# Who makes the weights' remainder in the first feed-forward loop: VectorE, or ScalarE with an accumulating DMA

## The chip, the cores and the metric

The kernel runs on one core of a Trainium2 chip. The metric is the device time of one execution in microseconds; lower is better. TensorE (PE in the profile) multiplies, VectorE (DVE), ScalarE (ACT) and GpSimd (POOL) work on tiles, SyncE (SP) starts most of the transfers, and sixteen DMA engines move the bytes.

## The reference

The reference computes two blocks on 512 tokens of width 1024. The change lies in the first step of the first block, a gated feed-forward layer with a hidden width of 2816:

```
def swiglu(x, w_gate, w_up, w_down):
    return (jax.nn.silu(x @ w_gate) * (x @ w_up)) @ w_down
...
h = h + 0.5 * swiglu(rms_norm(h, ffn1_norm[l]), ffn1_w_gate[l], ffn1_w_up[l], ffn1_w_down[l])
...
```

Attention, a second feed-forward layer, an mLSTM layer and a gated linear recurrence follow. All of it is in float32.

## The kernel before

**Products.** TensorE multiplies in the shorter format float32r. To keep float32 accuracy, each factor is split into a rounded part and a remainder (`w_hi`, `w_lo` for weights, `u_hi`, `u_lo` for activations), and each product is made of three matmuls: `w_hi` by `u_hi` (line 548), `w_hi` by `u_lo` (549), `w_lo` by `u_hi` (550). The activations lie transposed, 128 features by 512 tokens to a tile, so that each matmul moves 512 columns.

**The stream of weights.** The host cuts all weights into 315 units of 128 x 1024 floats (512 KB), in the order in which TensorE needs them. A unit holds eight 128 x 128 blocks, so that one unit takes 24 matmuls. Three buffers, `w_raw`, `w_hi` and `w_lo`, have two slots each; unit n uses slot n % 2. For each unit:

- SP loads `w_raw` (line 523). It waits until `lo_ready` says that the remainder of unit n - 2 is made, which is when `w_raw`'s slot is free.
- ACT writes `w_hi` (`split_raw`, line 1187) when the load has landed and TensorE has finished unit n - 2 (`unit_used`).
- DVE writes `w_lo = w_raw - w_hi` (`split_lo`, line 1784) and counts `lo_ready` up by one.
- TensorE waits for `lo_ready` to reach n + 1 (`unit_ready`), multiplies, and counts `unit_used` up.

So `lo_ready` counts units in order and is read by TensorE and by SP.

**The first feed-forward block** (`ffn` with `f == 0`). Units 0 to 43 are the columns of the gate and up weights in turn, 44 to 67 those of the down weights. For each of 22 hidden chunks TensorE makes a gate bank and an up bank; DVE scales them out of PSUM (`scaled`, line 1795), ACT takes silu of the gate (line 1256), DVE multiplies (line 1866), ACT writes `hid_hi` (line 1259) and DVE `hid_lo` (line 1788). A prologue handles the first chunks; then each engine has a loop over chunks 3 to 21, written as its own program. In chunk i of that loop ACT and DVE prepare units 2i + 2 and 2i + 3, that is units 8 to 45, 38 in all, while TensorE multiplies units 2i and 2i + 1.

**GpSimd** runs a straight program. Around this stage it holds `norm_sum(0)`, which adds up squares for the first norm, and `norm_sum(1)` (line 2607), which clears `sumsq` and adds up the squares that the down projection's loop brings later. Between the two it has nothing to do.

Of the kernel before, what the change touches and what calls it, by code (L numbers as in the profile page):

```python
# [20 lines left out]
F32 = mybir.dt.float32  # L21
F32R = mybir.dt.float32r
ACT = mybir.ActivationFunctionType
ALU = mybir.AluOpType
# [189 lines left out]
def build_program(nc, x_in, w_in, vec_in, bias_in, rope_in, maskb_in, ident_in, causal_in, out):  # L214
    ctx = ExitStack()
    with ctx:
        def sb(name, shape, dt=F32, scope=ctx):
            return scope.enter_context(nc.sbuf_tensor(name, shape, dt))

        def sem(name):  # L220
            return ctx.enter_context(nc.semaphore(name))
# [4 lines left out]
        ones = ones_r[:, :].bitcast(F32)  # L226
        ident = sb("ident", [P, P])
        eps = sb("eps", [P, 2])
        gg = sb("gg", [P, DC])
        x = sb("x", [P, DC, T])  # L230
        rstd = sb("rstd", [P, T])
# [134 lines left out]
        lo_ready = sem("lo_ready")  # L366
        unit_used = sem("unit_used")
        half_used = sem("half_used")
        bank_read = sem("bank_read")
        sq_ready = sem("sq_ready")  # L370
        sq_added = sem("sq_added")
# [806 lines left out]
        def _(act):  # L1178
# [3 lines left out]
            def split_raw(n):  # L1182

                act.wait_ge(raw_loaded[n.slot], (n.half() + 1).v(16))
                if n.i is not None or n.c >= 2:
                    act.wait_ge(unit_used, (n + (-1)).v())
                nc.scalar.activation(w_hi[:, n.slot, :], w_raw[:, n.slot, :], ACT.Copy).then_inc(hi_ready, 1)  # L1187
# [30 lines left out]
            def ffn(f, q, q_next, nu_next, gcol, u0, g0):  # L1218
                def gate_silu(i):
                    act.wait_ge(bank_read, g0 + 2 * i + 3)  # L1220
                    nc.scalar.activation(gate_act[:, :], gate[:, :], ACT.Silu).then_inc(gate_acted, 1)

                def hid_high(i):
                    act.wait_ge(hid_ready, f * F_CHUNKS + i + 1)
                    nc.scalar.activation(hid_hi[:, i:i + 1, :], hid[:, :].unsqueeze(1), ACT.Copy).then_inc(hid_hi_ready, 1)

                if f > 0:
                    sums_high(27)
                split_raw(Lin(u0 + 2))
                if f == 0:  # L1230
                    for m in range(3, 6):
                        norm_chunk(0, Lin(m), None, 0)
                    split_raw(Lin(u0 + 3))
                    for m in range(6, DC):
                        norm_chunk(0, Lin(m), None, 0)
                    split_raw(Lin(u0 + 4))
                norm_rms(q)
                act.preload_act_table(ACT.Silu)
                if f == 0:
                    split_raw(Lin(u0 + 5))  # L1240
                gate_silu(0)
                if f > 0:
                    split_raw(Lin(u0 + 3))
                hid_high(0)
                if f == 0:
                    split_raw(Lin(u0 + 6))
                    gate_silu(1)
                    hid_high(1)
                    gate_silu(2)
                    split_raw(Lin(u0 + 7))  # L1250
                    hid_high(2)
                with act.Fori(3 if f == 0 else 1, F_CHUNKS) as i:
                    n, g = Lin(u0, 2, i), Lin(g0, 2, i)
                    split_raw(n + 2)
                    act.wait_ge(bank_read, (g + 3).v())
                    nc.scalar.activation(gate_act[:, :], gate[:, :], ACT.Silu).then_inc(gate_acted, 1)  # L1256
                    split_raw(n + 3)
                    act.wait_ge(hid_ready, Lin(f * F_CHUNKS + 1, 1, i).v())
                    nc.scalar.activation(hid_hi[:, bass.ds(i, 1), :], hid[:, :].unsqueeze(1), ACT.Copy).then_inc(hid_hi_ready, 1)  # L1259
                with act.Fori(0, DC // 2) as i:  # L1260
                    for e in range(2):
                        n, g = Lin(u0 + 2 * F_CHUNKS + 3 * e, 6, i), Lin(g0 + 2 * F_CHUNKS + e, 2, i)
                        for part in range(3):
                            split_raw(n + part + 2)

                        act.wait_ge(bank_read, (g + 3).v())
                        if f == 0:
                            norm_chunk(q_next, Lin(e, 2, i), nu_next, gcol)
                        else:
                            double_chunk(Lin(e, 2, i))  # L1270
# [496 lines left out]
        def _(dve):  # L1767
# [13 lines left out]
            def split_lo(n):  # L1781

                dve.wait_ge(hi_ready, (n + 1).v())
                nc.vector.tensor_tensor(w_lo[:, n.slot, :], w_raw[:, n.slot, :], w_hi[:, n.slot, :].bitcast(F32), ALU.subtract)\  # L1784
                  .then_inc(lo_ready, 1)
# [32 lines left out]
            def ffn(f, q, nu_next, gcol, u0, g0, g_next=None):  # L1818
                def activated(i):
                    dve.wait_ge(gate_acted, f * F_CHUNKS + i + 1)  # L1820
                    nc.vector.tensor_tensor(hid[:, :], gate_act[:, :], up[:, :], ALU.mult).then_inc(hid_ready, 1)
                    dve.wait_ge(hid_hi_ready, f * F_CHUNKS + i + 1)
                    lo_part(hid_lo[:, i:i + 1, :], hid[:, :].unsqueeze(1), hid_hi[:, i:i + 1, :]).then_inc(hid_lo_ready, 1)

                def held(i, split, gate_ahead=False):
                    unit_done(Lin(u0 + 2 * i))
                    scaled(gate[:, :], None, HELD_BANKS[2 * i]).then_inc(bank_read, 1)
                    if split is not None:
                        split_lo(Lin(u0 + split))
                    unit_done(Lin(u0 + 2 * i + 1))  # L1830
                    scaled(up[:, :], None, HELD_BANKS[2 * i + 1]).then_inc(bank_read, 1)
                    if gate_ahead:
                        dve.wait_ge(gate_acted, f * F_CHUNKS + i + 1)
                        unit_done(Lin(u0 + 2 * i + 2))
                        scaled(gate[:, :], Lin(g0 + 2 * i + 2)).then_inc(bank_read, 1)
                    dve.wait_ge(bank_read, g0 + 2 * i + 4)
                    activated(i)

                if f > 0:
                    sums_low(2)  # L1840
                split_lo(Lin(u0 + 2))
                if f == 0:
                    split_lo(Lin(u0 + 3))
                    split_lo(Lin(u0 + 4))
                norm_rstd(q)
                if f == 0:
                    split_lo(Lin(u0 + 5))
                held(0, None if f == 0 else 3)
                if f == 0:
                    held(1, 6, gate_ahead=True)  # L1850
                    split_lo(Lin(u0 + 7))
                    unit_done(Lin(u0 + 5))
                    scaled(up[:, :], Lin(g0 + 5)).then_inc(bank_read, 1)
                    dve.wait_ge(bank_read, g0 + 8)
                    activated(2)
                with dve.Fori(3 if f == 0 else 1, F_CHUNKS) as i:
                    n, g = Lin(u0, 2, i), Lin(g0, 2, i)
                    split_lo(n + 2)
                    unit_done(n)
                    scaled(gate[:, :], g).then_inc(bank_read, 1)  # L1860
                    split_lo(n + 3)
                    unit_done(n + 1)
                    scaled(up[:, :], g + 1).then_inc(bank_read, 1)
                    dve.wait_ge(gate_acted, Lin(f * F_CHUNKS + 1, 1, i).v())
                    dve.wait_ge(bank_read, (g + 4).v())
                    nc.vector.tensor_tensor(hid[:, :], gate_act[:, :], up[:, :], ALU.mult).then_inc(hid_ready, 1)  # L1866
                    dve.wait_ge(hid_hi_ready, Lin(f * F_CHUNKS + 1, 1, i).v())
                    lo_part(hid_lo[:, bass.ds(i, 1), :], hid[:, :].unsqueeze(1), hid_hi[:, bass.ds(i, 1), :])\
                        .then_inc(hid_lo_ready, 1)
                with dve.Fori(0, DC // 2) as i:  # L1870
                    for e in range(2):
                        n, g = Lin(u0 + 2 * F_CHUNKS + 3 * e, 6, i), Lin(g0 + 2 * F_CHUNKS + e, 2, i)
                        for part in range(3):
                            split_lo(n + part + 2)
                        unit_done(n + 2)
                        add_to_x(Lin(e, 2, i), g, 0.5)
                        u_lo_chunk(nu_next, Lin(e, 2, i), gcol, g_next)
# [717 lines left out]
        def _(pool):  # L2595
# [12 lines left out]

            pool.dma_start(ident[:, :], ident_in).then_inc(ident_loaded, 16)
            norm_sum(0)  # L2610
            norm_sum(1)

            pool.wait_ge(stat_ready, 2)
# [282 lines left out]
```

## Time and profile before

| | |
|---|---|
| median of 2 runs | 1800.63 us (1800.59 to 1800.68) |
| span of the profiled execution, first to last instruction | 1798.8 us |
| TensorE busy in the span | 1790.1 us |
| VectorE busy | 1072.4 us |
| ScalarE busy | 775.2 us |
| GpSimd busy | 206.1 us |
| mean rate of the DMA engines | 99 GB/s |

The profile gives the profiled execution by its span alone; the runs' time lies 1.8 us above it. Busy times are sums over the whole program, whose stages differ, so the stage of the loop has to be read by itself. Matmuls overlap in the records: each lasts longer than the step to the next.

### The profile page before, as it was taken

The numbers are of one execution on the slowest core, as the hardware profiler recorded it, in microseconds if no ns is written. First come the engines' busy times: TensorE is split into PE (matmuls) and PEld (weight loads), VectorE is DVE, ScalarE is ACT, GpSimd is POOL, SyncE is SP. The second block draws the span as 40 slices with busy tenths as digits, with TensorE's granted clock in tenths as the row PEclk, the third lists the DMA queues.
The fourth block names the chain that finished last, engine by engine and source line by source line (L and its number), as shares of the span: only waits on it lengthen the run. The fifth ranks groups of instructions, "written<-read, shape, count | busy, mean of one in ns | idle before, by whom it ended". The sixth has DMA issues, their size and how long they took to land.

```text
span 1798.8 us, 22927 instructions
## 1 busy us (share of the span) xinstructions
PE 1790.1 (100%) x8322; PEld 1472.2 (82%) x8322; DVE 1072.4 (60%) x1339; ACT 775.2 (43%) x1103; POOL 206.1 (11%) x174
## 2 busy tenths in 40 slices
PE   9999999999999999999999999999999999999998
PEld 7888888888777788888888888888888888888887
DVE  6444443342778665444443348877577586868985
ACT  5333332223555544333333335454353454466673
POOL 3000000011000002000001110110201102213333
PEclk9999999999999999999999999999999999999999
DMA  4332333344321232332233323232222222233233
GB/s 157 99 99 93 94 105 105 105 145 131 110 77 60 70 95 94 97 101 93 93 99 106 107 93 105 89 99 94 83 94 87 93 85 80 85 106 106 94 129 117
DMA packets 51506, 178.63 MB, mean 99 GB/s; under 512 B 6168, under 2 KB 8344, under 8 KB 51440
## 3 DMA queue, kind: packets, MB, share of 16 engines
q1 hardware_dynamic: 48624, 169.10, 29.4%
q0 software_dynamic: 2384, 8.21, 1.5%
q8 instruction: 45, 0.74, 0.2%
q10 hardware_dynamic: 432, 0.40, 0.1%
q14 instruction: 21, 0.17, 0.0%
HBM read 173.48 MB, written 2.11 MB: 98 GB/s over the span
## 4 chain that ended last, share of the span: by engine, by line
PE 98%; DVE 1%; ACT 0%; DMA 0%; issue 0%; POOL 0%; ACTq 0%; DVEq 0%
PE banks L548 29%; PE banks L550 29%; PE banks L549 29%; PE banks L711 1%; PE banks L730 1%; PE banks L754 1%; PE banks L889 1%; PE banks L891 1%; PE banks L890 1%; PE banks L917 0%; PE banks L915 0%; PE banks L916 0%; PE banks L674 0%; PE banks L675 0%; PE banks L676 0%; PE banks L1101 0%
## 5 line engine op out<-in xcount | busy, mean ns | idle before, releaser
L1784 DVE TENSOR_TENSOR w_lo<-w_raw,w_hi 128x1024 fp32r<-128x1024 f32 x313 | 397.5, 1270 | 528.5 <-ACT w_hi L1187 527.6
L548 PE MATMUL banks<-u_hi,w_hi 128*128 128x512 f32 x1528 | 599.5, 392 | 0.8 <-DVE u_lo L1801 0.8
L550 PE MATMUL banks<-u_hi,w_lo 128*128 128x512 f32 x1528 | 595.0, 389 | 0.0
L549 PE MATMUL banks<-u_lo,w_hi 128*128 128x512 f32 x1528 | 594.6, 389 | 0.0
L1187 ACT ACTIVATE w_hi<-w_raw 128x1024 fp32r<-128x1024 f32 x313 | 331.4, 1059 | 512.5 <-PE banks L550 475.1
L548 PEld LDWEIGHTS banks<-u_hi,w_hi 128*128 128x128 f32 x1528 | 286.9, 188 | 61.6 <-issue 2.4
L550 PEld LDWEIGHTS banks<-u_hi,w_lo 128*128 128x128 f32 x1528 | 286.8, 188 | 60.5
L549 PEld LDWEIGHTS banks<-u_lo,w_hi 128*128 128x128 f32 x1528 | 287.0, 188 | 58.9 <-issue 0.5
L548 PE MATMUL banks<-hid_hi,w_hi 128*128 128x512 f32 x352 | 136.9, 389 | 0.0
L549 PE MATMUL banks<-hid_lo,w_hi 128*128 128x512 f32 x352 | 136.9, 389 | 0.0
L550 PE MATMUL banks<-hid_hi,w_lo 128*128 128x512 f32 x352 | 136.9, 389 | 0.0
L2607 POOL TENSOR_TENSOR sumsq<-sumsq,sq 128x512 f32<-128x512 f32 x38 | 57.8, 1520 | 611.6 <-ACT sq L1196 610.6
L549 PEld LDWEIGHTS banks<-hid_lo,w_hi 128*128 128x128 f32 x352 | 66.1, 188 | 13.8
L548 PEld LDWEIGHTS banks<-hid_hi,w_hi 128*128 128x128 f32 x352 | 66.1, 188 | 13.7
L550 PEld LDWEIGHTS banks<-hid_hi,w_lo 128*128 128x128 f32 x352 | 66.1, 188 | 13.6
L1259 ACT ACTIVATE hid_hi<-hid 128x512 f32 x40 | 25.3, 632 | 109.8 <-DVE hid L1866 109.8
L1256 ACT ACTIVATE gate_act<-gate 128x512 f32<-128x512 f32 x40 | 25.3, 632 | 75.7 <-DVE gate L1795 75.7
L1788 DVE TENSOR_TENSOR hid_lo<-hid,hid_hi 128x512 f32 (+1 forms) x44 | 30.5, 692 | 39.3 <-ACT hid_hi L1259 36.5
L2641 POOL TENSOR_TENSOR sumsq<-sumsq,sq 128x512 f32<-128x512 f32 x8 | 11.7, 1468 | 334.4 <-ACT sq L1214 334.4
L1351 ACT ACTIVATE prob<-prob,row 128x256 f32<-128x256 f32 (+2 forms) x64 | 33.9, 530 | 31.3 <-DVE row L2000 31.3
L1801 DVE SCALAR_TENSOR_TENSOR u_lo<-x,vecs,u_hi 128x512 fp32r<-128x512 f32 (+1 forms) x32 | 26.6, 847 | 23.4 <-ACT u_hi L1195 22.9
L548 PE MATMUL banks<-ry_hi,w_hi 128*128 128x512 f32 (+1 forms) x108 | 39.6, 367 | 0.0
(342 smaller groups left out, 2425.9 us busy)
## 6 DMA issues: line engine op xcount, KB each, us to landing
w_raw<-weights SPq DMA_DIRECT2D x315, 512.0 KB, 3.5
bias<-neighbour_bias POOLq DMA_DIRECT2D x8, 384.0 KB, 5.1
v_win<-v_a POOLq DMA_DIRECT2D x16, 128.0 KB, 5.0
out_t<-x SPq DMA_DIRECT2D x16, 128.0 KB, 1.8
x<-x_t SPq DMA_DIRECT2D x3, 512.0 KB, 6.7
nm<-gate_rows POOLq DMA_DIRECT2D x4, 256.0 KB, 4.1
fl<-gate_rows POOLq DMA_DIRECT2D x4, 256.0 KB, 3.6
rope<-rope_table POOLq DMA_DIRECT2D x1, 512.0 KB, 5.5
```

The source lines that it names most:

```text
L548: nc.tensor.matmul(o, wh, hi, start=start and k == 0, stop=False)
L549: nc.tensor.matmul(o, wh, lo, start=False, stop=False)
L550: ins = nc.tensor.matmul(o, wl, hi, start=False, stop=stop and k == len(pairs) - 1)
L711: ins = nc.tensor.matmul(bank[4 + 2 * (t % 2) + e][:, 0:nk], q_t, k_t, start=True, stop=True)
L1187: nc.scalar.activation(w_hi[:, n.slot, :], w_raw[:, n.slot, :], ACT.Copy).then_inc(hi_ready, 1)
L1256: nc.scalar.activation(gate_act[:, :], gate[:, :], ACT.Silu).then_inc(gate_acted, 1)
L1259: nc.scalar.activation(hid_hi[:, bass.ds(i, 1), :], hid[:, :].unsqueeze(1), ACT.Copy).then_inc(hid_hi_ready, 1)
L1351: ins = nc.scalar.activation(p, p, ACT.Exp, bias=r[:, e:e + 1], accum_out=r[:, 2 + e:3 + e])
L1784: nc.vector.tensor_tensor(w_lo[:, n.slot, :], w_raw[:, n.slot, :], w_hi[:, n.slot, :].bitcast(F32), ALU.subtract)\
L1788: return nc.vector.tensor_tensor(dst, src, hi.bitcast(F32), ALU.subtract)
L1801: nc.vector.scalar_tensor_tensor(at_chunk(u_lo, m), at_chunk(x, m), col, at_chunk(u_hi, m).bitcast(F32), ALU.mult, ALU.subtract).then_inc( ...
L2607: nc.gpsimd.tensor_tensor(sumsq[:, :], sumsq[:, :], sq[:, m % 2, :], ALU.add).then_inc(sq_added, 1)
```

## The change

In the first block's loop alone, the remainder of units 8 to 45 is made in another way. ACT, behind `w_hi`, also writes the negated rounded unit into `w_lo` (an activation with scale -1, which rounds to the same format). GpSimd then starts a DMA that adds `w_raw` to `w_lo` in place, waits until it has landed, writes one column of a small tile `told`, and with that counts `lo_ready` up. DVE no longer makes these remainders; behind the loop it waits until all of them are counted. The 38 steps on GpSimd stand between `norm_sum(0)` and `norm_sum(1)`.

```
@@ semaphores and a small tile
+        told = sb("told", [P, 2])
+        neg_ready = sem("neg_ready")
+        lo_added = [sem("lo_added0"), sem("lo_added1")]
@@ ScalarE, ffn
+                def negated(n):
+                    if f == 0:
+                        nc.scalar.activation(w_lo[:, n.slot, :], w_raw[:, n.slot, :], ACT.Copy, scale=-1.0).then_inc(neg_ready, 1)
+
                 with act.Fori(3 if f == 0 else 1, F_CHUNKS) as i:
                     n, g = Lin(u0, 2, i), Lin(g0, 2, i)
                     split_raw(n + 2)
+                    negated(n + 2)
                     act.wait_ge(bank_read, (g + 3).v())
                     nc.scalar.activation(gate_act[:, :], gate[:, :], ACT.Silu).then_inc(gate_acted, 1)
                     split_raw(n + 3)
+                    negated(n + 3)
@@ VectorE, ffn
                 with dve.Fori(3 if f == 0 else 1, F_CHUNKS) as i:
                     n, g = Lin(u0, 2, i), Lin(g0, 2, i)
-                    split_lo(n + 2)
+                    if f > 0:
+                        split_lo(n + 2)
                     unit_done(n)
                     scaled(gate[:, :], g).then_inc(bank_read, 1)
-                    split_lo(n + 3)
+                    if f > 0:
+                        split_lo(n + 3)
...
+                if f == 0:
+                    dve.wait_ge(lo_ready, u0 + 2 * F_CHUNKS + 2)
                 with dve.Fori(0, DC // 2) as i:
@@ GpSimd
             norm_sum(0)
+            for n in range(2 * F_CHUNKS - 6):
+                pool.wait_ge(neg_ready, n + 1)
+                pool.dma_start(w_lo[:, n % 2, :].bitcast(F32), w_raw[:, n % 2, :], accum_op=ALU.add).then_inc(lo_added[n % 2], 16)
+                pool.wait_ge(lo_added[n % 2], 16 * (n // 2 + 1))
+                nc.gpsimd.memset(told[:, n % 2:n % 2 + 1], 0.0).then_inc(lo_ready, 1)
             norm_sum(1)
```

## Rows read from the trace of the kernel before

**Rows 1.** The page: busy time by engine, and the chain that ended last.

```profile
PE 1790.1 (100%) x8322; PEld 1472.2 (82%) x8322; DVE 1072.4 (60%) x1339; ACT 775.2 (43%) x1103; POOL 206.1 (11%) x174
...
PE 98%; DVE 1%; ACT 0%; DMA 0%; issue 0%; POOL 0%; ACTq 0%; DVEq 0%
```

**Rows 2.** Windows, the loop's stretch: PE, PEld, DVE, ACT, POOL busy, granted clock, DMA share, GB/s.

```profile
47.20:250.00 202.80, 202.80 (x896) 167.91 (x896) 92.84 (x111) 63.70 (x75) 0.00 (x0) 1.00 0.30 96
```

**Rows 3.** Groups by line in the loop's stretch (busy us, mean ns, idle before).

```profile
L550 PE MATMUL banks<-u_hi,w_lo 128*128 128x512 f32 x296 | 115.1, 389 | 0.0
...
L1784 DVE TENSOR_TENSOR w_lo<-w_raw,w_hi 128x1024 fp32r<-128x1024 f32 x38 | 46.6, 1226 | 92.0 <-ACT w_hi L1187 92.0
L1187 ACT ACTIVATE w_hi<-w_raw 128x1024 fp32r<-128x1024 f32 x38 | 40.3, 1061 | 53.8 <-PE banks L550 53.8
```

**Rows 4.** Timeline, one unit of the loop: start, duration, engine, line, operation.

```profile
199.13 0.39 PE L550 MATMUL banks<-u_hi,w_lo 128*128 128x512 f32 x1
...
199.35 0.39 PE L548 MATMUL banks<-u_hi,w_hi 128*128 128x512 f32 x1
...
199.55 1.06 ACT L1187 ACTIVATE w_hi<-w_raw 128x1024 fp32r<-128x1024 f32 x1 [0.97 <-PE banks L550]
...
200.64 1.23 DVE L1784 TENSOR_TENSOR w_lo<-w_raw,w_hi 128x1024 fp32r<-128x1024 f32 x1 [1.22 <-ACT w_hi L1187]
...
202.04 0.33 SPq L523 DMA_DIRECT2D w_raw<-weights  x1
...
204.57 0.39 PE L550 MATMUL banks<-u_hi,w_lo 128*128 128x512 f32 x1
...
204.79 0.39 PE L548 MATMUL banks<-u_hi,w_hi 128*128 128x512 f32 x1
...
204.99 1.06 ACT L1187 ACTIVATE w_hi<-w_raw 128x1024 fp32r<-128x1024 f32 x1 [1.86 <-PE banks L550]
```

**Rows 5.** Timeline of GpSimd: start, duration, operation, idle before.

```profile
0.25 0.10 POOL L2890 MEMSET const-float32-0.0<- 128x1 f32 x1 [0.25 <-issue]
...
1116.20 0.58 POOL L2647 DMA_DIRECT2D nm<-gate_rows  x1 [3.55 <-DMA gate_rows<-g_row]
1120.50 1.29 POOL L2655 TENSOR_TENSOR nmask<-nm,causal 128x512 f32<-128x512 f32 x1 [3.72 <-DMA nm<-gate_rows]
```

**Rows 6.** DMA view, single issues on GpSimd's queue: size, us from issue to landing.

```profile
bias<-neighbour_bias POOLq DMA_DIRECT2D x1, 384.0 KB, 3.4
...
nm<-gate_rows POOLq DMA_DIRECT2D x1, 256.0 KB, 4.2
...
rope<-rope_table POOLq DMA_DIRECT2D x1, 512.0 KB, 5.5
```

**Rows 7.** DMA view, 47 to 250 us: the queue's packets, MB, share; the loads.

```profile
q1 hardware_dynamic: 5368, 19.50, 30.2%
...
w_raw<-weights SPq DMA_DIRECT2D x37, 512.0 KB, 3.5
```

**Rows 8.** DMA view, 438 to 450 us, copies from SBUF to SBUF beside loads.

```profile
q0 software_dynamic: 615, 1.71, 58.4%
...
v_win<-v_a POOLq DMA_DIRECT2D x16, 128.0 KB, 5.0
w_raw<-weights SPq DMA_DIRECT2D x3, 512.0 KB, 6.5
```

**Rows 9.** Windows, stretches where TensorE has gaps (columns as in rows 2).

```profile
6.00:8.00 2.00, 1.23 (x4) 0.43 (x3) 1.52 (x3) 1.80 (x3) 0.00 (x0) 1.00 1.06 398
1790.00:1798.80 8.80, 1.98 (x14) 1.62 (x14) 4.70 (x13) 1.06 (x3) 1.42 (x2) 0.74 0.68 233
```

**Rows 10.** Timeline behind the loop: ScalarE's last unit of it and first `u_hi`.

```profile
248.51 1.06 ACT L1187 ACTIVATE w_hi<-w_raw 128x1024 fp32r<-128x1024 f32 x1 [1.86 <-PE banks L550]
...
266.71 0.72 ACT L1195 ACTIVATE u_hi<-x,vecs  x1 [2.18 <-DVE x L1815]
```

## The prediction

> **What bounds the kernel now.** I read the page first: TensorE is busy 1790.1 of 1798.8 us and the chain that ended last is 98% TensorE [rows 1]. So work taken off another engine can give nothing back by itself; the change can only pay if TensorE's own work shrank, and it does not. What remains is what the change could cost: does a unit's remainder still come before TensorE asks for it?
>
> The windows of the loop's stretch come next: TensorE is busy for all 202.80 us at a granted clock of 1.00, which is the upper level of 2.4 GHz; DVE has 92.84 us of work, ACT 63.70, GpSimd none, and the DMA engines are 30% busy [rows 2]. The groups by line say that 38 remainders cost DVE 46.6 us, 1.23 each, and 38 rounded parts cost ACT 40.3 us, 1.06 each [rows 3]. DVE also waits 92.0 us for ACT in front of them: it is not short of time.
>
> The timeline of one unit gives the slack [rows 4]. TensorE's first matmul of a unit starts at 199.35, that of the next at 204.79: a unit takes **5.44 us**. A matmul is recorded for 0.39 us, but 24 in 5.44 us make a step of 0.227; the last matmul of a unit starts at 204.57 and ends at 204.96, so from a unit's first start to its last end are 5.61 us. The unit that ended at 199.52 (199.13 + 0.39) freed a slot: ACT starts on it at 199.55, DVE at 200.64, and the remainder is done at 201.87. TensorE needs it at 204.79. From the end of one unit to the start of the one two later there are thus 5.27 us, of which 2.35 are used; **the slack is 2.92 us**.
>
> **The change, part by part.** DVE loses 38 x 1.23 = 46.6 us. None lies on the chain [rows 1, 3]: gain zero.
>
> ACT gets 38 more activations of the same shape and type as `w_hi`, 1.06 us each [rows 3]: 40.3 us beside 63.70 in 202.80. They lie inside a unit's preparation. For silu and `hid_hi`, queued behind them on ACT, they are hidden: in each unit's 5.44 us ACT then has twice 1.06 and one of the short activations.
>
> The subtraction of 1.23 us is thus replaced by: the negation 1.06, a handoff to GpSimd, the DMA (call it D, from issue to landing), a handoff back, the one-column write, a handoff to TensorE. For the handoffs: GpSimd's `nm` transfer was issued at 1116.20, landed 4.2 later and released the next instruction at 1120.50, so 0.1 [rows 5, 6]; I take 0.1 for each of the three. A one-column write took 0.10 [rows 5]. With 0.03 from TensorE to ACT [rows 4] the preparation becomes C = 0.03 + 1.06 + 1.06 + 0.10 + D + 0.10 + 0.10 + 0.10 = **2.55 + D**, where 5.27 are free. It is hidden up to D = 2.7.
>
> No row shows an accumulating DMA, so D is bounded by its neighbours. From below: 384 KB on GpSimd's queue landed in 3.4 us [rows 6]. The loads took 30.2% of sixteen engines over 203 us for 19.50 MB, which is 50.3 engine-us per MB, or 1.65 us of all sixteen for one unit (0.524 MB) [rows 7]. 384 KB (0.393 MB) are then 1.24 us of moving and 2.16 us fixed, and a plain copy of a unit lands in 2.16 + 1.65 = **3.8**. That is the price if reading the destination and adding are free. A gain (below nothing) is excluded because 3.8 already exceeds 2.7. From above: the copies from SBUF to SBUF took 58.4% of sixteen engines over 12 us for 1.71 MB, 65.6 engine-us per MB, so 2.15 us a pass for a unit [rows 8]; three passes one after the other (read, read, write), with a load of 1.65 among them, give 2.16 + 6.45 + 1.65 = **10.3**.
>
> I take two passes over the data, as both operands have to be read, at the loads' rate, since a unit spans all partitions like a load: 2.16 + 3.30 = 5.5. The load of the slot just released falls in the same time: SP issues it 0.17 us after the remainder is done (202.04 behind 201.87 [rows 4]), while the other slot's addition runs. Both use the sixteen engines, so 1.65 more: **D = 7.1**. It lies nearest to a 512 KB transfer on the same queue with others beside it, 5.5 for one pass [rows 6].
>
> With two slots, each slot's round is a preparation and a unit's multiplication, and gives one unit; two rounds run side by side. The period is (5.61 + C) / 2 = (5.61 + 9.65) / 2 = 7.63 us. GpSimd is the other limit: it holds one addition at a time, D + 0.3 = 7.4, just below. Per unit 7.63 - 5.44 = 2.19 us are lost, over 38 units **83 us**. On the span that is 1882, and with the 1.8 us that the runs lie above it 1884.
>
> **Moved and added waits.** `lo_ready` now comes from GpSimd, so SP's loads start later with it. From the release, TensorE needs 5.6 us for the unit before ACT may touch the next in that slot; a load that takes 3.5 [rows 7] is hidden, and one that takes 6.5, as beside the copies [rows 8], would be about 1 us late per round, 0.5 per unit, 19 us in all: inside the range. `norm_sum(1)` now starts behind the loop; ACT needs its clearing first at 266.71, 18 us behind its last unit of the loop at 248.51 [rows 10], so this costs nothing. The new wait on DVE holds back its remainder of unit 46 and all behind it. By the numbers above unit 45 is counted 9.65 us after unit 43 ends; ACT's rounded part of unit 46 is ready at 7.63 + 1.09 = 8.72, so DVE loses 0.9 us, and TensorE is then busy with unit 45: hidden by some 4 us. After that the old preparation of 2.35 us is back, and nothing is lost later.
>
> **The rivals.**
>
> *The addition is slower than its reads, and GpSimd's queue is the bound.* Above D = 7.6 GpSimd's own round, D + 0.3, exceeds (8.16 + D) / 2 and every further microsecond costs 38 us instead of 19. At the upper end D = 10.3 the period is 10.6, the loss 5.16 x 38 = 196 us, the time 1997. For it: GpSimd waits for each landing before it issues the next, so nothing overlaps. Against: the DMA engines were 70% idle here [rows 2].
>
> *The addition rides free, and the change is not slower beyond measure.* Place: the DMA engines' reads of `w_lo` run in the shadow of those of `w_raw`, and the load slips into the gaps. D = 3.8, C = 6.35, period 5.98, loss 0.54 x 38 = 21 us: 1821. It decides at the 2% bound (2%, 36 us, is about what a measurement of this kernel can tell from no change), a loss of 0.95 us per unit, which is D = 4.7. For it: 384 KB landed in 3.4 [rows 6]. Against: 512 KB with company took 5.5 [rows 6]. The Trainium skill speaks for this rival: "DMA: Bandwidth & Descriptors", section "Anatomy of one DMA — SWDGE (gpsimd) path", fits a transfer on GpSimd's queue as about 2.0 us plus its bytes at 436 GB/s. By that fit a unit takes, as an estimate, 3.2 us and the time would be 1810; rows 6 lie above that fit for the plain transfers.
>
> *The clock falls.* TensorE will stand still some 2 us in each 7.6. Where it was busy 1.23 of 2 us the granted clock stayed at 1.00; where it was busy 1.98 of 8.8 us it fell to a mean of 0.74 [rows 9]. If the whole loop ran at the lower level (1.2 GHz), a unit would take 10.88, more than the period of 7.63, and be the bound itself: 5.44 x 38 = 207 us lost, 2007. Against: the share here, 71%, is nearer to the first row. The Trainium skill, "TensorE: Matmul & The Clock Gate", section "HAM oscillation — how this bites in real kernels", describes a kernel whose waits for data throttle it again in every tile; no row of this trace shows that in a steady loop.
>
> A gain has no mechanism that I can find: no matmul is removed, and TensorE has no idle time in the loop.
>
> **How the numbers follow.** Chances: the forecast (D from 4.7 to 7.6) 0.55; GpSimd's queue as the bound 0.26; the addition free 0.12; the clock 0.06; something that makes it faster 0.01. The predicted time is the likeliest case's, 1884. The range takes in both bounds of D, 1821 and 1997, and the clock's case at its upper edge: 1822 to 2002. Faster by over 2% has 0.01, within 2% has 0.12, slower 0.87.
>
> **What would show it.** In the loop, TensorE's first matmul of a unit should start every 7.6 us instead of 5.44 and wait for GpSimd's `told`; the addition's landing should read some 7 us (3.8: free; over 7.6: GpSimd never idle between additions and the steps evenly spaced); DVE should lose 46.6 us of work; from unit 46 on the step should be 5.44 again, and all later stages shifted by one amount. The granted clock should stay at 1.00. I am wrong if the addition lands outside 3.8 to 10.3, if loads become the last to arrive, or if the loss lies outside the loop.

## The result, and the profile after

The changed kernel takes 1850.9 us (1850.19 to 1851.62, 2 runs), 1.0277 times the time before, with a 95% interval of 1.0247 to 1.0307. It is slower, by 50.3 us; the forecast was 1884, by 83 us. The profiled execution took 1850.19 us at a span of 1848.2, 49.4 us longer than the span before.

The windows of the loop's stretch (columns: PE, PEld, DVE, ACT, GpSimd busy, granted clock, DMA share, GB/s) answer to [rows 2]:

```profile
47.20:250.00 202.80, 177.55 (x743) 136.77 (x741) 41.96 (x61) 78.07 (x93) 29.66 (x61) 1.00 0.67 158
```

TensorE, busy for all 202.80 us before, now stands still for 25 of them. DVE's work has fallen from 92.84 to 41.96, the DMA engines' share has risen from 0.30 to 0.67, and the clock stays at its upper level.

The chain that ended last names what came in (from the page; before it was 98% TensorE [rows 1]), and the waits from 47 to 300 us say who waits for whom (us in total, times, longest):

```profile
PE 91%; DMA 5%; issue 1%; ACT 1%; DVE 0%; POOL 0%; ACTq 0%; DVEq 0%
...
POOL told L2628 <- DMA w_lo<-w_raw: 154.8, 38, 5.7
ACT w_hi L1190 <- PE banks L553: 154.0, 39, 5.0
...
POOL w_lo L2626 <- ACT w_lo L1257: 80.8, 38, 23.1
...
PE banks L551 <- POOL told L2628: 33.3, 38, 2.4
```

TensorE waits 38 times for GpSimd's report (the write of `told`, which counts `lo_ready` up), GpSimd 38 times for the landing of its addition, and GpSimd also waits 38 times for ACT's negation (the longest of these, 23.1 us, is the wait for the first). ACT waits for TensorE and never for a load.

The timeline of one round answers to [rows 4] (start, duration, engine, line, operation):

```profile
203.83 0.39 PE L553 MATMUL banks<-u_hi,w_lo 128*128 128x512 f32 x1
...
204.25 1.06 ACT L1190 ACTIVATE w_hi<-w_raw 128x1024 fp32r<-128x1024 f32 x1 [3.88 <-PE banks L553]
204.95 0.10 POOL L2628 MEMSET told<- 128x1 f32 x1 [3.93 <-DMA w_lo<-w_raw]
205.10 0.50 PE L551 MATMUL banks<-u_hi,w_hi 128*128 128x512 f32 x1 [0.88 <-POOL told L2628]
205.22 1.04 ACT L1257 ACTIVATE w_lo<-w_raw 128x1024 fp32r<-128x1024 f32 x1
206.56 0.86 POOL L2626 DMA_DIRECT2D w_lo<-w_raw  x1 [1.51 <-ACT w_lo L1257]
...
211.48 0.10 POOL L2628 MEMSET told<- 128x1 f32 x1 [4.06 <-DMA w_lo<-w_raw]
211.63 0.50 PE L551 MATMUL banks<-u_hi,w_hi 128*128 128x512 f32 x1 [0.80 <-POOL told L2628]
```

A unit ends at 204.22 (203.83 + 0.39); the unit two later starts at 211.63, so a preparation is 7.41 us where 5.27 were free. Inside it: both activations end at 206.26; GpSimd issues 0.3 later, at 206.56; the report starts 4.92 behind the issue. The step, from one unit's first matmul to the next's, is 211.63 - 205.10 = 6.53 us instead of 5.44.

The DMA view gives the landings; first the page's row for all 38 additions, then the view from 60 to 290 us (queue: packets, MB, share of sixteen engines):

```profile
w_lo<-w_raw POOLq DMA_DIRECT2D x38, 512.0 KB, 4.8
...
q0 software_dynamic: 5048, 18.36, 41.9%
q1 hardware_dynamic: 5040, 18.35, 25.2%
...
w_raw<-weights SPq DMA_DIRECT2D x35, 512.0 KB, 3.5
```

An addition lands in **4.8 us**; the loads, at 3.5, are as before [rows 7]. An addition takes 41.9% x 16 x 230 / 18.36 = 84 engine-us per MB, or 2.75 us of all sixteen engines for a unit.

**Where the 49.4 us lie.** The start of ACT's rounded part serves as a marker of each unit. Unit 8 starts at 46.95 here and at 47.23 before; unit 46 at 295.88 and 253.95: 42.2 us have come in over 38 steps, 1.11 each. The next step is a case of its own. Timelines of ACT and GpSimd, then the windows around it:

```profile
295.88 1.06 ACT L1190 ACTIVATE w_hi<-w_raw 128x1024 fp32r<-128x1024 f32 x1 [4.07 <-PE banks L553]
305.68 1.06 ACT L1190 ACTIVATE w_hi<-w_raw 128x1024 fp32r<-128x1024 f32 x1 [8.74 <-PE banks L553]
...
291.59 0.86 POOL L2626 DMA_DIRECT2D w_lo<-w_raw  x1 [1.55 <-ACT w_lo L1257]
298.14 0.10 POOL L2628 MEMSET told<- 128x1 f32 x1 [5.70 <-DMA w_lo<-w_raw]
...
290.00:296.00 6.00, 5.76 (x24) 4.43 (x24) 1.39 (x2) 1.93 (x4) 0.89 (x2) 1.00 0.78 175
296.00:302.00 6.00, 3.71 (x9) 2.94 (x10) 1.23 (x1) 0.94 (x1) 0.56 (x2) 0.72 0.36 112
302.00:310.00 8.00, 8.00 (x36) 6.57 (x35) 1.23 (x1) 1.31 (x2) 0.00 (x0) 1.00 0.24 65
```

The last addition, that of unit 45, lands in 6.5 us, TensorE waits 2.45 us for it, and behind that wait the granted clock is 0.72 over six microseconds: part of them at the lower level of 1.2 GHz. The step from unit 46 to 47 takes 9.80 us instead of 5.44, 4.4 us more. From there to the last matmuls the shift stays within 0.5 us of 46.3. The last 2.9 us come behind all matmuls. The view of the program's closing line has this row of GpSimd (duration in ns, then start):

```profile
L216 POOLq DRAIN  x1: 7703/7703/7703, 1840.3 to 1840.3; - x1
```

Before, the same instruction, GpSimd's last, took 4605 ns and began at 1793.7. The sum is 42.2 + 4.4 + 2.9 = 49.5, against 49.4 measured.

### The profile page after: what moved, and what is told of

It reads as the page before. It is cut to its first block, busy times and chain, and to the rows that moved or that the text cites. A ratio compares the mean times of both kernels' runs of the same rounds, so it can differ in the third digit from the quotient of the medians.

```text
span 1848.2 us, 22965 instructions
## 1 busy us (share of the span) xinstructions
PE 1803.3 (98%) x8322; PEld 1470.5 (80%) x8322; DVE 1031.2 (56%) x1301; ACT 806.8 (44%) x1141; POOL 241.6 (13%) x250
## 4 chain that ended last, share of the span: by engine, by line
PE 91%; DMA 5%; issue 1%; ACT 1%; DVE 0%; POOL 0%; ACTq 0%; DVEq 0%
PE banks L551 27%; PE banks L553 27%; PE banks L552 27%; DMA w_lo<-w_raw 5%; ACT w_lo L1257 1%; PE banks L714 1%; PE banks L733 1%; PE banks L757 1%; PE banks L892 1%; PE banks L894 1%; PE banks L893 1%; PE banks L920 0%; PE banks L918 0%; PE banks L919 0%; PE banks L677 0%
## 5 line engine op out<-in xcount | busy, mean ns | idle before, releaser
L1793 DVE TENSOR_TENSOR w_lo<-w_raw,w_hi 128x1024 fp32r<-128x1024 f32 x275 | 352.2, 1281 | 443.4 <-ACT w_hi L1190 436.6
L2620 POOL TENSOR_TENSOR sumsq<-sumsq,sq 128x512 f32<-128x512 f32 x38 | 57.7, 1519 | 388.0 <-ACT sq L1199 387.0
L1804 DVE TENSOR_TENSOR up<-banks,rstd 128x512 f32<-128x512 f32 x44 | 30.2, 686 | 110.9 <-PE banks L553 110.9
L1804 DVE TENSOR_TENSOR gate<-banks,rstd 128x512 f32<-128x512 f32 x44 | 30.2, 686 | 58.0 <-PE banks L553 58.0
L2696 POOL TENSOR_TENSOR sumsq<-hh 128x512 f32<-128x512 f32 x4 | 5.1, 1282 | 294.8 <-DVE hh L2135 294.8
```

The lines of the kernel that those rows point to most:

```text
L1804: return nc.vector.tensor_tensor(dst, bank[g.slot if b is None else b][:, :], rstd[:, :], ALU.mult)
L2620: nc.gpsimd.tensor_tensor(sumsq[:, :], sumsq[:, :], sq[:, m % 2, :], ALU.add).then_inc(sq_added, 1)
```

## The experiments

The theory: each slot's round is a preparation and a multiplication, so a step is (5.61 + preparation) / 2, and half of what is added to a preparation is lost per unit. The first rival: GpSimd's queue sets the step, one addition behind the other. The second: the work given to ACT or GpSimd costs time as such. Behind the first results a third question came up, what load and addition do to each other. A "gap" below is the time from GpSimd's report to its issue of the next addition; the same report releases SP's load some 0.25 us later.

### Negation first

```
-                    split_raw(n + 2)
-                    negated(n + 2)
+                    both(n + 2)     # waits as split_raw, then the negated unit, then the rounded one
...
                 pool.wait_ge(lo_added[n % 2], 16 * (n // 2 + 1))
+                pool.wait_ge(hi_ready, n + 9)
```

> ScalarE writes the negated unit first and the rounded unit behind it; GpSimd also waits for the rounded unit before it counts lo_ready up. Nothing is left out. Theory (the round of a slot: half of a preparation and a multiplication): the addition starts 0.97 us earlier, the step falls by 0.48 us, the time by 18 us to about 1832 us. Rival (the turnaround of additions on GpSimd's queue sets the step): the additions are as long as before, 1851 us.

Measured: 1864.66 us (1862.06 to 1867.98), 1.0357 times before (1.034 to 1.0375). Both theories missed: it is 14 us slower than the changed kernel, not faster. GpSimd's timeline from 152 us, SP's at that time, and the DMA view from 60 to 280 us:

```profile
152.20 0.10 POOL L2632 MEMSET told<- 128x1 f32 x1 [6.09 <-DMA w_lo<-w_raw]
152.44 0.86 POOL L2629 DMA_DIRECT2D w_lo<-w_raw  x1
159.35 0.10 POOL L2632 MEMSET told<- 128x1 f32 x1 [6.05 <-DMA w_lo<-w_raw]
159.59 0.86 POOL L2629 DMA_DIRECT2D w_lo<-w_raw  x1
...
152.47 0.33 SPq L526 DMA_DIRECT2D w_raw<-weights  x1
...
w_raw<-weights SPq DMA_DIRECT2D x32, 512.0 KB, 4.3
w_lo<-w_raw POOLq DMA_DIRECT2D x32, 512.0 KB, 6.8
```

With the negation early, GpSimd finds the next one ready when it reports, and issues 0.24 us later. SP's load is released by the same report: the two are issued at 152.44 and 152.47. The addition now lands in 6.8 us instead of 4.8 and the load in 4.3 instead of 3.5, and in the rounds shown GpSimd is never idle: its own round gives the step of 7.15 us (6.96 in the mean over the loop, by ACT's markers). The slot's round comes out nearly the same, (5.61 + 7.41 - 0.97 + 2.0) / 2 = 7.03, so this kernel does not tell the two bounds apart. In the changed kernel the load is issued 0.3 us behind a report (152.24 behind 151.97) and the next addition 1.6 us behind it (206.56 behind 204.95), so the load has a head start of some 1.3 us. The new theory: the landing depends on how far the addition trails the load.

### A plain copy

```
-... w_raw[:, n % 2, :], accum_op=ALU.add).then_inc(...)
+... w_raw[:, n % 2, :]).then_inc(...)
```

> The DMA copies the raw unit over the negated one in place of adding, so the remainder is not made (left out: the subtraction; the third product is that of the raw unit). It prices the second read and the addition. With the forecast's lower bound of 3.8 us for a plain copy the landing falls by 1.0 us from 4.8: theory of the slot's round, step less by 0.5 us, 1832 us; rival of GpSimd's queue, step less by 1.0 us, 1813 us. If reading the destination and adding are free, it lands in 4.8 us and takes 1851 us.

Measured: 1811.5 us (1811.02 to 1812.09), 1.0059 (1.0042 to 1.0075). The DMA view from 60 to 240 us:

```profile
q0 software_dynamic: 4608, 16.78, 22.7%
...
w_lo<-w_raw POOLq DMA_DIRECT2D x32, 512.0 KB, 2.9
```

The copy lands in 2.9 us, below the forecast's lower bound of 3.8, and moves at 22.7% x 16 x 180 / 16.78 = 39 engine-us per MB, 1.28 us per unit. So adding instead of copying costs 1.9 us of landing in the changed kernel. The DMA engines' time per unit differs by 2.75 - 1.28 = 1.5 us and the issue by 0.33 (0.86 instead of 0.53); that the 1.9 us are made of these two is not shown. With the handoffs of the changed kernel the preparation is 7.41 - 1.9 = 5.5, the step 5.56, 5 us over the loop: by the markers of units 8 and 46, at 47.59 and 260.51, it is 6.2 us. Both numbers given beforehand assumed a landing that was not there: the rival's 1813 lies near by luck, and with 2.9 us in place of 3.8 its own step would be below 5.44.

### VectorE adds

```
+            def added(n):
+                dve.wait_ge(neg_ready, (n + (-7)).v())
+                nc.vector.tensor_tensor(w_lo[:, n.slot, :], w_raw[:, n.slot, :], w_lo[:, n.slot, :].bitcast(F32), ALU.add).then_inc(lo_ready, 1)
...
-            for n in range(2 * F_CHUNKS - 6): ...   # GpSimd's part
```

> ScalarE's 38 negations stay, but VectorE adds the raw unit to them (1.23 us) and GpSimd has no part. Theory: preparation 0.03 + 0.97 + 1.04 + 0.03 + 1.23 = 3.3 us, less than the 5.27 us that are free, so 1801 us as before the change, and GpSimd's end of the program as long as before. Rival (ScalarE's added work delays silu or the hidden part): some of the 50 us stay.

Measured: 1801.45 us (1801.17 to 1802.02, 10 runs), 1.0004 (0.9994 to 1.0013). As the theory had it. Groups by line, 47.2 to 250 us (busy us, mean ns, idle before):

```profile
L551 PE MATMUL banks<-u_hi,w_hi 128*128 128x512 f32 x296 | 115.1, 389 | 0.0
...
L1257 ACT ACTIVATE w_lo<-w_raw 128x1024 fp32r<-128x1024 f32 x38 | 39.6, 1041 | 0.0
```

ACT's 39.6 us of negations are there, and line 551, where TensorE waits for a remainder, has no idle time before it: the second rival falls for ACT.

### GpSimd subtracts

```
+                pool.wait_ge(hi_ready, n + 9)
+                nc.gpsimd.tensor_tensor(w_lo[:, n % 2, :], w_raw[:, n % 2, :], w_hi[:, n % 2, :].bitcast(F32), ALU.subtract).then_inc(lo_ready, 1)
```

> No negation and no DMA: GpSimd subtracts the rounded unit from the raw one itself, two halves' worth of its 1.3 to 1.5 us additions, 2.6 to 3.0 us. Theory (the DMA's latency is the price, not GpSimd as an engine): preparation 0.03 + 1.06 + 0.3 + 2.8 + 0.1 = 4.3 us, less than 5.27, so 1801 us. Rival (handing the step to GpSimd costs it): over 1810 us.

Measured: 1801.17 us (1800.86 to 1802.13, 10 runs), 1.0003 (0.9993 to 1.0013). The windows of the loop, and two of its groups by line:

```profile
47.20:250.00 202.80, 202.80 (x897) 167.91 (x896) 73.39 (x75) 61.58 (x75) 91.21 (x38) 1.00 0.28 96
...
L1792 DVE TENSOR_TENSOR hid_lo<-hid,hid_hi 128x512 f32 x18 | 34.1, 1897 | 16.4 <-ACT hid_hi L1263 16.4
...
L2621 POOL TENSOR_TENSOR w_lo<-w_raw,w_hi 128x1024 fp32r<-128x1024 f32 x38 | 93.7, 2465 | 132.1 <-ACT w_hi L1190 132.1
```

GpSimd works 2.47 us on each unit, twice DVE's time, and TensorE is busy throughout: the slack of 2.92 us holds it. So the second rival falls for GpSimd too: what costs is the DMA's latency, not the engine. Nor does anything come back for DVE's relief. That relief is also smaller than 46.6 us: DVE's work falls from 92.84 to 73.39 us only, mostly because its `hid_lo`, which runs beside GpSimd's subtraction, takes 1.90 us in place of 0.69. Here that too is hidden.

### The report later

```
+                nc.gpsimd.tensor_tensor(sqb[:, n % 2, :], rstd[:, :], rstd[:, :], ALU.add)
                 nc.gpsimd.memset(told[:, n % 2:n % 2 + 1], 0.0).then_inc(lo_ready, 1)
```

> GpSimd adds one 128x512 tile (1.3 to 1.5 us) of no use between the landing and the report; nothing is left out. Theory, the slot's round alone: step up by half of 1.4, 0.7 us, +27 us, 1878 us, additions landing in 4.8 us as before. With the collision that the negation-first kernel showed: a longer step brings the next addition closer behind the report and so onto the load (0.8 us behind it instead of 1.6), additions land in 5 to 6.8 us and the time goes to 1885 to 1925 us. Rival, GpSimd's queue: step up by the whole 1.4 us, 1904 us at landings of 4.8 us.

Measured: 1900.69 us (1898.9 to 1901.74), 1.0556 (1.0539 to 1.0574). The time alone lies near the queue rival's 1904, but the landings do not (DMA view from 60 to 240 us, windows from 60 to 300, then three additions in GpSimd's timeline):

```profile
w_lo<-w_raw POOLq DMA_DIRECT2D x23, 512.0 KB, 6.1
...
60.00:300.00 240.00, 189.70 (x732) 145.12 (x730) 45.60 (x61) 77.10 (x91) 60.15 (x91) 0.94 0.58 132
...
120.58 0.88 POOL L2626 DMA_DIRECT2D w_lo<-w_raw  x1 [1.74 <-ACT w_lo L1257]
125.42 1.03 POOL L2628 TENSOR_TENSOR sqb<-rstd 128x512 f32<-128x512 f32 x1 [3.96 <-DMA w_lo<-w_raw]
126.40 0.09 POOL L2629 MEMSET told<- 128x1 f32 x1
126.97 0.88 POOL L2626 DMA_DIRECT2D w_lo<-w_raw  x1 [0.48 <-ACT w_lo L1257]
133.17 1.48 POOL L2628 TENSOR_TENSOR sqb<-rstd 128x512 f32<-128x512 f32 x1 [5.32 <-DMA w_lo<-w_raw]
134.59 0.09 POOL L2629 MEMSET told<- 128x1 f32 x1
134.63 0.87 POOL L2626 DMA_DIRECT2D w_lo<-w_raw  x1
141.86 1.03 POOL L2628 TENSOR_TENSOR sqb<-rstd 128x512 f32<-128x512 f32 x1 [6.36 <-DMA w_lo<-w_raw]
```

At a median of 6.1 us they lie where the collision had been put, and the loads are slower too (4.0). The useless work took 1.1 us in the mean, not 1.4, so that the round alone would give 1872 and GpSimd's queue 1892: both are too small. The three additions show the collision inside one kernel. The first is issued 1.8 us behind the report of 118.76 and GpSimd goes on 4.8 us later; the second is issued 0.57 us behind a report and takes 6.2, the third 0.04 us behind one, ahead of the load of 134.86, and takes 7.2. Over the whole loop it is the same: 4.6 to 5.2 us at gaps of 1.5 us and more, 6.0 to 6.7 between 0.3 and 0.7, about 7 below 0.3. TensorE is busy 79% of the stretch and the granted clock is 0.94 in the mean, so the lower level also has a part, which this kernel does not separate; and where a gap is 0.04 us GpSimd has no idle time, so its queue has a part as well.

### Small loads, with the negation first and in the changed order

```
-                    sp.dma_start(w_raw[:, k, :], w_in[bass.ds(i * 2 + k, 1)]...
+                    sp.dma_start(w_raw[:, k, 0:cols], w_in[bass.ds(i * 2 + k, 1), :, 0:cols]...   # cols = 128 for units 10 to 45
```

> The negation-first kernel with the loads of units 10 to 45 cut to their first 128 of 1024 columns (left out: the other columns, so the products use stale weights). Theory (load and addition collide when issued together): the additions fall from 6.8 us to 4.8 or less, GpSimd no longer bounds, preparation 6.3, step 5.96, time about 1826 us. Rival (additions issued back to back are slow by themselves): landings stay at 6.8, time at 1865 us.

> The changed kernel with the same small loads (left out: columns 128 to 1023 of units 10 to 45). If the load already gets out of the way of the addition in the changed kernel: landings stay at 4.8 and the time at 1851 us. If it still shares the engines for part of the time: landings fall below 4.8, by 0.5 us at most, and the time by 19 us per us of landing, to 1841 us or more.

Measured: 1826.51 us (1824.29 to 1827.81) with the negation first, 1.0138 (1.0121 to 1.0155); 1844.04 us (1843.3 to 1844.7) in the changed order, 1.0239 (1.0222 to 1.0256). The row of the additions is the same in both; in the DMA views from 60 to 240 us it reads, for the negation first and for the changed order:

```profile
w_lo<-w_raw POOLq DMA_DIRECT2D x31, 512.0 KB, 4.5
```

```profile
w_lo<-w_raw POOLq DMA_DIRECT2D x28, 512.0 KB, 4.5
```

Beside a load of an eighth of the size, an addition lands in 4.5 us in either order. The gap no longer matters: at one of 0.74 us an addition took 4.6 us here, and 6.0 beside a full load in the changed kernel. So the full load costs an addition 0.3 us in the changed kernel and 2.3 when both are issued together, and the negation-first kernel, freed of the collision, gains what the round's theory had promised: 1844 - 1826.5 = 17.5 us for 0.97 us less preparation (18 by the formula).

### Half an addition

```
-... w_lo[:, n % 2, :].bitcast(F32), w_raw[:, n % 2, :], accum_op=ALU.add
+... w_lo[:, n % 2, 0:T].bitcast(F32), w_raw[:, n % 2, 0:T], accum_op=ALU.add
```

> The DMA adds the first 512 of a unit's 1024 columns only (left out: the remainder of the other half, whose third product uses the negated rounded part). It parts the landing into a fixed share and one that grows with bytes. By the DMA engines' time for whole additions in the changed kernel (2.75 us of all sixteen per unit) the landing falls by 1.4 us to 3.4, the preparation to 6.0, the step to 5.8, the time to about 1820 us. If the landing is mostly fixed, it stays over 4.3 us and the time over 1840 us.

Measured: 1818.79 us (1817.68 to 1819.48), 1.01 (1.0083 to 1.0117). From the DMA view, 60 to 240 us:

```profile
w_lo<-w_raw POOLq DMA_DIRECT2D x31, 256.0 KB, 3.3
```

Half the bytes land 1.5 us earlier, so, if the landing is a fixed share and one in proportion to the bytes, about 1.8 us of the 4.8 are fixed and 3.0 go with the bytes. By the formula the step is 5.8; ACT's markers of units 8 and 46, at 47.45 and 267.64, give 5.79.

### The last two units by VectorE

```
-                with dve.Fori(3 if f == 0 else 1, F_CHUNKS) as i:
+                def chunk(i, own):              # own: split_lo as before; ScalarE has the like, without the negations
...
+                last = F_CHUNKS - 1 if f == 0 else F_CHUNKS
+                with dve.Fori(3 if f == 0 else 1, last) as i:
+                    chunk(i, f > 0)
                 if f == 0:
-                    dve.wait_ge(lo_ready, u0 + 2 * F_CHUNKS + 2)
+                    dve.wait_ge(lo_ready, u0 + 2 * F_CHUNKS)
+                    chunk(F_CHUNKS - 1, True)
...
-            for n in range(2 * F_CHUNKS - 6):
+            for n in range(2 * F_CHUNKS - 8):
```

> VectorE makes the remainders of the loop's last two units (44 and 45) as before the change, GpSimd 36 instead of 38; nothing is left out. Theory: two steps' loss (2.2 us) goes, and the last addition's late landing with the clock's fall behind it (3.2 us) goes too, or moves to the last addition that is left: 1845.5 us if it goes, 1848.7 us if it moves. The end of GpSimd's program stays 3.1 us longer.

Measured: 1846.97 us (1844.97 to 1848.02), 1.0258 (1.0241 to 1.0275); the profiled execution was the fastest of the four. GpSimd's timeline at its last addition, and the windows around the loop's end:

```profile
279.21 0.86 POOL L2635 DMA_DIRECT2D w_lo<-w_raw  x1 [1.58 <-ACT w_lo L1257]
284.04 0.10 POOL L2637 MEMSET told<- 128x1 f32 x1 [3.96 <-DMA w_lo<-w_raw]
...
280.00:300.00 20.00, 19.23 (x86) 15.59 (x85) 6.55 (x8) 4.45 (x5) 0.64 (x3) 1.00 0.46 126
```

The last addition lands like the others and the clock stays at 1.00: in the profile the late landing goes. It belongs to unit 45, not to whichever addition is last. The median lies between the two numbers given beforehand, so its runs do not decide this alone. In the changed kernel unit 45's addition falls together with a fetch of 16 KB of instructions, at 293.55, some 3.5 us after TensorE has gone over to the down products. Unit 45's transfer is in flight at such a fetch in other kernels too. It is late in the plain copy (4.3 us in place of 2.9) and with small loads in both orders (6.6 and 7.3 in place of 4.5, beside unit 46's load, which is full again), but hardly with the later report (5.2 at a gap of 1.7 us) and not with the negation first (6.5); and with half the addition it is late (4.0 in place of 3.3) though the fetch comes some 1 us before its issue. That the fetch makes it late was not tried by itself and stays open.

## Why the prediction was right, and where its size was off

**The bound and the slack: right.** Taking work off DVE gave nothing: the kernel in which GpSimd subtracts takes DVE's 46.6 us of remainders away [rows 3] and stands at 1801.17 beside 1800.78 for the kernel before. A preparation of up to 5.27 us is hidden: GpSimd's subtraction and ACT's added 39.6 us cost nothing measurable.

**The round: right.** (5.61 + 7.41) / 2 = 6.51, measured 6.53 in the round shown; as the preparation is read in the same round, the other kernels are the test. With half the addition, and with small loads in the changed order and with the negation first, the formula gives steps of 5.76, 6.36 and 5.88 us, and the markers of units 8 and 46 give 5.79, 6.42 and 5.92. GpSimd's queue was not the bound of the changed kernel: it waited 57.7 us for 37 negations, 1.6 each. The prediction had it as a rival from 7.6 us of landing on; in the negation-first kernel the two bounds lie together at 6.8, since that order shortens the rest of the preparation.

**The landing D: the term that was mis-sized.** 7.1 forecast, 4.8 measured, and it was a sum of three. The plain transfer was put at 3.8 and is 2.9: the fixed 2.16 was worked out from a transfer out of the device's memory, and the copy inside SBUF moves at 39 engine-us per MB instead of 50. (The copy is issued 2.5 us or more behind the report, so that the load, which lands in 3.4, is nearly over.) The second operand was put at 1.65 and costs 1.6 (4.5 - 2.9). The load was put at 1.65 and costs 0.3. The last, 1.35 of the 2.3 us, is the step that failed: the prediction said that the load falls into the other slot's addition and adds its whole engine time, and did not follow the order in time. The load is released by the report; the next addition has to wait for TensorE to end a unit and for ACT's two activations, and comes 1.6 us behind. The two still overlap, by some 2 us in the round shown, but at little cost. With D at 4.8 the forecast's own formula gives (5.61 + 2.55 + 4.8) / 2 = 6.48 us, and 40 us over the loop in place of 83; the markers give 42.

The Trainium skill, "DMA: Bandwidth & Descriptors", section "Anatomy of one DMA — SWDGE (gpsimd) path", gives by its fit, as an estimate, 3.2 us for a transfer of this size. The plain copy agrees with it within 0.3, and the addition, at 4.5 with a small load beside it, lies 1.3 above.

**How near it was.** The measured D lies at the lower edge of the forecast's case, 4.7 to 7.6. (By the prediction's own formula the 2% bound, a period of 6.39, is D = 4.6 and not 4.7.) By the formula 4.8 us alone come to 1840, 2.2%, so the rival of a free addition was missed by 0.2 us of landing; a part of the measured 2.8% is owed to costs that the prediction put at nothing, below, and that the total came as near to 83 as 50.3 is partly luck. The stated range, 1822 to 2002, is also a little narrower than the 1821 to 2007 that it is said to take in; the result lies far from both ends.

**The handoffs: too small by 0.2.** ACT to GpSimd took 0.3, not 0.1. The two activations overlap, 2.01 us together instead of 2.12, which takes half of that back.

**"Nothing is lost later": wrong by 6 us.** The late last addition with the clock behind it cost 4.4 - 1.1 = 3.3, and GpSimd's closing drain 2.9 (it is itself 3.1 longer). Every kernel here with the loop's DMAs on GpSimd's queue has a drain of 7.5 to 7.7 us, the plain copy too, and the two without them 4.6, as before. The drain goes with their number: 7703 - 4605 ns for 38 of them and 7540 - 4605 for 36 are both 82 ns for each. The new wait on DVE held its remainder of unit 46 from 296.94, when ACT's rounded part was ready, to 298.46, 1.5 us in place of the 0.9 forecast; it was still done at 299.7, while TensorE worked on unit 45, so it cost nothing. The moved `norm_sum(1)` cost nothing either.

**The clock: right for the loop, not for its end.** It stayed at the upper level with gaps of about 1.1 us in 6.5. The rival came true in part where the waits grew: once behind the wait of 2.45 us, and with the later report in a mean of 0.94.

## What to carry to other kernels

When a step of a double-buffered chain gets longer, add up the whole preparation against the time that the other slot covers; only the excess costs, and half of it per unit, until the engine that serves both slots has no idle time. An accumulating DMA here is a latency of 4.5 us for 512 KB where VectorE takes 1.23 and GpSimd 2.47, so it belongs where several microseconds are covered. When two transfers run side by side, look in the timeline at which is issued first and by how much: 0.03 us between load and addition, in place of 1.3, made 2 us of landing.

## What the runs showed of the hardware that was not expected

- An accumulating DMA from SBUF to SBUF takes 84 engine-us per MB, a plain copy 39; its issue holds GpSimd 0.86 us instead of 0.53.
- Making the chain shorter made the kernel slower: 0.97 us less preparation moved the addition onto the load, and both landed later (6.8 instead of 4.8, 4.3 instead of 3.5).
- GpSimd's last instruction took 7.5 to 7.7 us instead of 4.6 in each kernel that had 36 or 38 more DMAs on its queue, some 1500 us behind the last of these: 82 ns for each.
- GpSimd's subtraction slowed VectorE beside it: `hid_lo` took 1.90 us instead of 0.69.
